# Order of the two heads' score products in the HGRN2 levels, and place of ScalarE's weight split

### What is the reference?

```
def step(s, inp):
    qc, kc, vc, gc = inp
    b = jnp.cumsum(gc, axis=2)
    ...
    rel = jnp.exp(jnp.where(lower, b[:, :, :, None, :] - b[:, :, None, :, :], -jnp.inf))
    scores = jnp.einsum("bhtd,bhtsd,bhsd->bhts", qc, rel, kc)
    o = o_inter + jnp.einsum("bhts,bhse->bhte", scores, vc)
```

### Which lines change?

Two things change. In `level_products`, TensorE's products alternated between the two heads; now all of head 0 are issued, then all of head 1. Each head now waits just before its own products for its own bank, and signals right behind them, where before both waits stood ahead of all products and both signals behind. In ScalarE's program, the split of the next weight slab in a slot stood right behind the copies of the 128 and 256 levels; now it stands behind the Exp of the decays, the copy of the recurrence's output, and the squares, roots and Silu of the readout.

```diff
-                    banks, rs = [level_bank(i, h) for h in range(2)], [slice(64 * h, 64 * h + 64) for h in range(2)]
                     for h in range(2):
+                        bank = level_bank(i, h)
+                        r = slice(64 * h, 64 * h + 64)
                         if 2 * i + h >= 3:
                             pe.wait_ge(*level_read(l, 2 * i + h - 3))
-                    if i == 0:
-                        pe.wait_ge(*sig("hq").at((l, 1)))
-                    mm = [None, None]
-                    if m <= 64:
-                        for t in act_t:
-                            o = (t - act_t[0]) * P
-                            for h, r in enumerate(rs):
+                        elif i == 0:
+                            pe.wait_ge(*sig("hq").at((l, 1)))
+                        if m <= 64:
+                            for t in act_t:
+                                o = (t - act_t[0]) * P
                                 if m == 0:
                                     ks, qs = k_sum[r, p, t * P:(t + 1) * P], hqT[r, p, t * P:(t + 1) * P]
                                 else:
                                     ks, qs = d[r, T + o:T + o + P], d[r, o:o + P]
-                                mm[h] = nc.tensor.matmul(banks[h][:, t * P:(t + 1) * P], ks, qs, start=True, stop=True)
-                    elif m == 128:
-                        for s in act_t:
-                            t = s + 1 - 2 * (s % 2)
-                            so, to = [(v - act_t[0]) * P for v in (s, t)]
-                            for h, r in enumerate(rs):
-                                mm[h] = nc.tensor.matmul(banks[h][:, s * P:(s + 1) * P], d[r, T + so:T + so + P], d[r, to:to + P], start=True, stop=True)
-                    else:
-                        for s in range(2):
-                            for way in range(2):
-                                for h, r in enumerate(rs):
-                                    mm[h] = nc.tensor.matmul(banks[h][:, s * SEQ:(s + 1) * SEQ], d[r, 2 * SEQ + way * SEQ + s * P:2 * SEQ + way * SEQ + (s + 1) * P],
-                                                             d[r, way * SEQ:(way + 1) * SEQ], start=(way == 0), stop=(way == 1))
-                    for h in range(2):
-                        mm[h].then_inc(*sig("s_ps").did((l, i, h)))
+                                mm = nc.tensor.matmul(bank[:, t * P:(t + 1) * P], ks, qs, start=True, stop=True)
+                        elif m == 128:
+                            for s in act_t:
+                                t = s + 1 - 2 * (s % 2)
+                                so, to = [(v - act_t[0]) * P for v in (s, t)]
+                                mm = nc.tensor.matmul(bank[:, s * P:(s + 1) * P], d[r, T + so:T + so + P], d[r, to:to + P], start=True, stop=True)
+                        else:
+                            for s in range(2):
+                                for way in range(2):
+                                    mm = nc.tensor.matmul(bank[:, s * SEQ:(s + 1) * SEQ], d[r, 2 * SEQ + way * SEQ + s * P:2 * SEQ + way * SEQ + (s + 1) * P],
+                                                          d[r, way * SEQ:(way + 1) * SEQ], start=(way == 0), stop=(way == 1))
+                        mm.then_inc(*sig("s_ps").did((l, i, h)))
...
-                    if in_slab(l, n) is not None:
-                        split.up_to(min(in_slab(l, n) + 2, slab_at[("in", l, "dv", 1)]))
                     if 0 <= k + 2 < len(steps) and steps[k + 2][2]:
...
                         nc.scalar.activation(g, g, ACT.Silu).then_inc(*sig("hg_silu").did(l))
+                    if in_slab(l, n) is not None:
+                        split.up_to(min(in_slab(l, n) + 2, slab_at[("in", l, "dv", 1)]))
                     if kh and t < 2:
```

### What does the profiler show before the change?

The page is one execution under the profiler, slowest core; times in us unless marked ns, Lnnn a source line. Parts: engine busy times, 40 slices in busy tenths (PEclk is TensorE's granted clock), DMA queues, the critical chain, the costliest instruction groups (busy, mean ns, idle before and its releaser), DMA issues.

```text
span 1872.6 us, 25797 instructions
## 1 busy us (share of the span) xinstructions
PE 1790.8 (96%) x9086; PEld 1438.1 (77%) x9086; DVE 1241.5 (66%) x1460; ACT 1000.1 (53%) x1171; POOL 101.4 (5%) x148
## 2 busy tenths in 40 slices
PE   5999999899999999999998899999999999999997
PEld 2888745778888888888746778888888888888886
DVE  2665466453334332664565588989999989889997
ACT  3552355342222222463345377777777777777775
POOL 0173000000000000035000000000000000000000
PEclk9999999999999999999997899999999999999999
DMA  8322177322223232232274389999999999999997
GB/s 302 117 96 82 41 252 234 104 68 90 90 90 113 68 99 95 83 121 68 82 248 154 117 291 364 371 356 344 367 364 360 342 374 360 374 329 356 369 368 262
DMA packets 213164, 410.30 MB, mean 219 GB/s; under 512 B 13760, under 2 KB 62016, under 8 KB 213056
## 3 DMA queue, kind: packets, MB, share of 16 engines
q1 hardware_dynamic: 213056, 408.76, 62.5%
HBM read 407.66 MB, written 1.05 MB: 218 GB/s over the span
## 4 chain that ended last, share of the span: by engine, by line
PE 88%; DVE 5%; ACT 3%; issue 2%; DMA 1%; POOL 0%; SPq 0%; ACTq 0%; DVEq 0%; PEldq 0%
PE acc L789 25%; PE acc L863 20%; PE acc L793 13%; PE acc L867 10%; PE tmp L929 2%; PE acc L941 2%; PE acc L1247 2%; PE acc L1005 1%; PE tmp L1076 1%; PE acc L929 1%; PE acc L1027 1%; PE tmp L783 1%; PE tmp L1110 1%; PE tmp L1225 1%; ACT w_hi L421 1%
## 5 line engine op out<-in xcount | busy, mean ns | idle before, releaser
L1961 DVE TENSOR_TENSOR w_lo<-e_raw,w_hi 128x2048 fp32r<-128x2048 f32 (+1 forms) x288 | 599.3, 2110 | 69.7 <-ACT w_hi L1468 68.9
L1468 ACT ACTIVATE w_hi<-e_raw 128x2048 fp32r<-128x2048 f32 (+1 forms) x288 | 504.8, 1774 | 147.9 <-PE acc L793 147.6
L863 PE MATMUL acc<-w_hi,hT_hi 128*128 128x512 f32 (+3 forms) x752 | 293.6, 392 | 7.0 <-DVE hT_lo L2425 5.5
L863 PE MATMUL acc<-w_hi,hT_lo 128*128 128x512 f32 (+3 forms) x752 | 287.6, 384 | 0.0
L789 PE MATMUL acc<-w_hi,hg_hi 128*128 128x512 f32 x704 | 278.4, 395 | 2.7 <-issue 1.2
L789 PE MATMUL acc<-w_hi,hg_lo 128*128 128x512 f32 x704 | 274.4, 390 | 0.0
L424 DVE TENSOR_TENSOR w_lo<-raw,w_hi 128x2048 fp32r<-128x2048 f32 (+2 forms) x68 | 152.9, 2264 | 109.5 <-ACT w_hi L421 109.3
L867 PE MATMUL acc<-w_lo,hT_hi 128*128 128x512 f32 (+3 forms) x752 | 196.7, 383 | 2.2 <-DVE w_lo L424 2.2
L793 PE MATMUL acc<-w_lo,hg_hi 128*128 128x512 f32 x704 | 189.0, 390 | 1.0 <-DVE w_lo L1961 1.0
L421 ACT ACTIVATE w_hi<-raw 128x2048 fp32r<-128x2048 f32 (+2 forms) x68 | 125.7, 1871 | 88.1 <-PE acc L867 85.9
L863 PEld LDWEIGHTS acc<-w_hi,hT_hi 128*128 128x128 f32 x752 | 142.2, 189 | 39.1 <-DVE hT_lo L2425 6.0
(11 more groups left out here) (326 smaller groups left out, 2343.2 us busy)
## 6 DMA issues: line engine op xcount, KB each, us to landing
e_raw<-moe_w_gate SPq DMA_DIRECT2D x183, 512.0 KB, 6.1
e_raw<-moe_w_up SPq DMA_DIRECT2D x180, 512.0 KB, 6.2
e_raw<-moe_w_down SPq DMA_DIRECT2D x176, 512.0 KB, 6.1
raw<-w_mod SPq DMA_DIRECT2D x96, 512.0 KB, 5.0
raw<-w_in SPq DMA_DIRECT2D x44, 512.0 KB, 4.7
raw<-ffn_w_gate SPq DMA_DIRECT2D x22, 512.0 KB, 4.1
raw<-ffn_w_up SPq DMA_DIRECT2D x22, 512.0 KB, 5.1
raw<-ffn_w_down SPq DMA_DIRECT2D x20, 512.0 KB, 4.7
```

Of the source, the lines that this page charges most:

```text
L863: nc.tensor.matmul(bank[:, 0:bb - a], st[:, k0 + kk, t * P:(t + 1) * P], hi[:, kk, a:bb], start=(first and kk == 0 and st is st_hi), stop= ...
L1468: ins = nc.scalar.activation(hi, src, ACT.Copy)
L1961: ins = tt(lo, src, hi.bitcast(F32), ALU.subtract)
```

### What were the times without the change?

| | us |
|---|---|
| median of 3 runs | 1874.46 (1873.14 to 1880.28) |
| profiled execution | 1874.46 |
| its span | 1872.6 |
| TensorE busy | 1790.8 (96%) |
| VectorE busy | 1241.5 (66%) |
| ScalarE busy | 1000.1 (53%) |
| GpSimd busy | 101.4 (5%) |

### What happened to the run time?

New time over old: 1.0179, so slower.

| | before | after |
|---|---|---|
| median, us | 1878.28 (5 runs) | 1913.01 (5 runs) |
| lowest to highest, us | 1873.14 to 1880.28 | 1909.3 to 1914.68 |
| span of the profiled execution, us | 1872.6 | 1909.3 |
| its mean granted clock of TensorE | 0.986 | 0.977 |

The ratio is 1.0179, 95% interval 1.0162 to 1.0198. The 34.7 us added are more than the 27.5 us forecast, and 1913.0 lies above the range's end of 1911. The miss of the range is narrow: fifteen executions of the kernel after are on record in all, 1904.6 to 1914.7 us, and their median is 1911.1. The forecast also stood on the first three runs of the kernel before (1874.5 us), where five runs give 1878.3.

A forecast was written before the change was run, and what follows sets the result against it. The prediction took TensorE to bound the input projections of both layers. It summed 1874.5 us before, 21.5 for lost overlap and 6 for the moved split to 1902 us, range 1892 to 1911, with 0.94 for slower by over 0.5%.

The forecast's parts named there:

- That TensorE sets the time where the change acts: Input projections of both layers: TensorE is busy 84.34 of 85 us, so every microsecond added there moves all that follows.
- The overlap of the two halves of the array: Level products of both layers: the new order loses nearly all side-by-side running of the 64-row halves, +21 to 22 us.
- loses nearly all of this overlap, except where the halves meet: Levels: first layer's 18 from 1.09 to about 1.75 us, second's 0.65 to about 0.9, four 256-column levels 1.93 to 3.4.
- The moved split: Slab slots under levels: ScalarE's late copy delays VectorE's subtraction and the score bank's emptying for TensorE, about +6 us.
- the count, 2 to 3 us more at three levels: Slab slots lie under four levels in each layer; 2 to 3 us more expected at three of them, about +6 us.
- That a bank now holds up only its own half: Waits for the score bank: separate waits return part of the moved split's cost, already counted in its 6 us.
- The way to a time that is not slower: Successive products of one half overlap like alternating ones; earlier Exp and separate waits remove the few stalls: about 1872 us.

### Why was the prediction wrong: right in the direction and in the chain of waits, wrong in both sizes?

**Main cause of the measured outcome.** Of the 34.7 us that the change added, the move of ScalarE's weight split makes 26 to 29 (alone it gave 1904.3 us against 1877.8, ratio 1.0156) and the new order of the products 8 to 9 (alone 1886.2 us, ratio 1.0049), each measured without the other. In the changed kernel the moved split stands behind an Exp that waits for GpSimd's decays. VectorE waits in order for the copy `w_hi`, with the read of the score bank behind it, and TensorE runs out of free banks ahead of five levels. The proof is the run in which ScalarE's split stayed late and VectorE's half was put behind that read: 1877.5 us, ratio 1.0002. With the split alone moved, about half of the cost is the idle time itself (15.9 us in five stalls and 0.6 in a sixth, against 2.0 us in three before); the other half is TensorE's clock, which fell from 2.4 to 1.2 GHz behind the stalls (granted clock 0.51 from 118.9 to 122.3 us in the kernel after). With needless products put into the five gaps it stayed at 1.00 there, and the kernel took 1891.1 us in place of 1904.3. The transfers of weights are not what slows the passes behind a stall: with the gaps filled eight of them took 1.70 us at full clock while 401 GB/s moved, and in the kernel after four took 1.39 us in place of 0.75 with nothing moving.

**Two errors that partly cancel.** The forecast was 27.5 us on 1874.5, the measured 34.7 on 1878.3. Of the 11 us between 1902 and 1913, 4 are the starting value, taken from three runs. The other 7 are what is left of two larger errors with opposite signs: the order was put 12 to 13 us too high and the split 20 to 23 us too low. That the total came so near to the range is luck.

**That TensorE sets the time where the change acts.** Right. It was busy for 84.34 of the 85 us from 95 to 180 us, and what was added there stayed: with the full change TensorE is 19.2 us behind its old position at 190 us and still 19.3 at 810 us, 35.2 behind when the second layer's levels end, and the profiled span ends 36.7 us later. (2.4 of these came ahead of the second layer's levels, from a lower clock that the profile before did not have at that place.)

**The overlap of the two halves of the array: +21.5 us forecast, 8 to 9 measured.** Right that alternating halves run side by side (sixteen passes in 1.09 us). The step that failed is that the new order "loses nearly all of this overlap, except where the halves meet": the meeting was taken for about one pass and is worth about four. In a first-layer level of the kernel after (eight passes for each head), the first pass of the second head starts with the fifth of the first, ahead of three passes that stand before it in the program. A level of two tiles has four passes for each head, so in the second layer it overlaps as fully as before: 0.65 us both times, where +4.5 us in all was forecast. A level of four tiles has eight, and went to 1.64 us, not 1.75: +9.9 us for 18, not +12. The 256-column levels went from 1.93 to 2.90 us, not 3.4: +4 us, not +5. By these durations the order costs 14 us; the timed runs show 8 to 9. Most of the difference lies in the clock: with the order alone changed the mean granted clock was 0.985 to 0.988 in all five runs, against 0.981 to 0.984 in 18 of 20 runs of the kernel before, and in its profile TensorE's lag falls from 15.7 to 11.3 us in the second layer's attention, with 6.8 us at the lower clock there in place of 13.7. Why is open.

**The moved split: +6 us forecast, 26 to 29 measured.** Right in the chain (decay, Exp, copy, subtraction, read of the bank, TensorE), which the trace shows link by link. The size failed in two steps. The first is the count, 2 to 3 us more at three levels: with the split alone moved there are five stalls, each 2.4 to 3.6 us, 14.5 us more idle time than before. The second is that a stall was priced at its idle time alone, with no term for the clock. Before the change the clock read 1.00 in this stage, where TensorE idled for at most 0.8 us at a time; behind the new stalls it fell, and eight passes took 3.05 us where they take 1.70.

On the clock the Trainium skill ("TensorE: Matmul & The Clock Gate", What's actually happening) says that the array's clock is gated by how busy the array has lately been. The trace agrees: 0.51 right behind a stall, 1.00 in the stretch behind that one, and 1.00 throughout where the gap was filled.

**That a bank now holds up only its own half.** Right in sign: with both parts changed the waits for the bank leave 9.5 us of idle time, against 16.5 with the split alone, and the trace shows the first head's products running while the second's bank is awaited. What this is worth in time was not measured apart.

**The way to a time that is not slower** (no overlap lost, the few stalls removed, about 1872 us) did not come about; for the second layer's short levels its first half holds, as they lost no overlap.

### What carries over to other kernels?

An engine that runs in order hands a wait on to all that stands behind it, through two engines if need be: before moving a producer later, look at what its consumer has queued behind the wait, and move that ahead if it frees a bank. Price a new stall of a saturated TensorE at its idle time plus what the products behind it lose at half clock; in this kernel, with stalls of 2.4 to 3.6 us, that about doubled it. Products in the two row halves need not alternate one by one to overlap: for a level of sixteen passes, runs of two float32 products (four passes) gave 1.19 us where strict alternation gave 1.09, runs of four gave 1.64. And when parts of a forecast have opposite errors, test the parts alone: the total can look nearly right.

### What did the runs show of the hardware that was not expected?

- A pass of the second row half started 0.33 us before the last pass of the first half that stood ahead of it in the program did (0.55 against 0.88 us behind the level's first pass).
- The same wait, at the same place of the program, need not have the same price: just ahead of the second layer's levels TensorE idles for 1.47 and 1.85 us in every kernel, waiting for split weights. Behind it the profile of the kernel before shows full clock, the others 3.4 or 6.8 us at half clock. Where it was 6.8, that put 2.3 to 2.8 us between the profiles that no edit made.
- Filling five gaps of 2.4 to 3.6 us with products that nothing needs made the kernel faster: 1891.1 us with them, 1904.3 without.
- The lower clock also followed shorter idle stretches: in the kernel after, 1.05 us of idle time before 137.6 us and 3.4 us at half clock from 139.3 us on.
